# One step of differential attention to a slot, rotary products in rotating PSUM banks, and the retention key states of all heads together

**Profiler page.** One profiled execution on the slowest core, in us unless ns is written; L12 is line 12 of the kernel. 1 busy time (PEld: TensorE's weight loads), 2 busy tenths in 40 slices (PEclk: granted clock), 3 DMA queues, 4 the chain that ended last, 5 costly groups with the idle time before them and its releaser, 6 DMA issues.

```text
span 1695.0 us, 25842 instructions
## 1 busy us (share of the span) xinstructions
PE 1541.5 (91%) x9974; PEld 1355.4 (80%) x9974; DVE 931.7 (55%) x1484; ACT 733.8 (43%) x1255; POOL 121.4 (7%) x145
## 2 busy tenths in 40 slices
PE   6999989789999978997898899999997889989996
PEld 6999988578999966875677778888776677779996
DVE  5777777437777656655442335333416425446654
ACT  5444463454444554245433363222335235545443
POOL 3700000130000030001000000000000002010000
PEclk9999998899999989999998999999999999999998
DMA  8766543327777633521121123333222232224662
GB/s 289 227 194 199 186 162 102 125 81 245 236 245 236 199 100 122 177 88 36 38 75 50 52 73 100 110 102 106 93 87 87 64 102 71 67 78 150 206 208 101
DMA packets 74583, 223.23 MB, mean 132 GB/s; under 512 B 6656, under 2 KB 26112, under 8 KB 73856
## 3 DMA queue, kind: packets, MB, share of 16 engines
q1 hardware_dynamic: 54528, 195.20, 35.7%
q10 hardware_dynamic: 19968, 26.82, 4.9%
HBM read 220.94 MB, written 1.05 MB: 131 GB/s over the span
## 4 chain that ended last, share of the span: by engine, by line
PE 76%; DVE 10%; ACT 6%; DMA 5%; issue 2%; POOL 0%; SPq 0%; DVEq 0%; ACTq 0%
PE ps L479 63%; DMA ring<-stream 5%; PE ps L489 3%; DVE w_lo L413 2%; ACT w_hi L1112 2%; ACT area L1385 1%; PE ps L898 1%; PE ps L882 1%; DVE mod_junk L1618 1%; PE ps L939 1%; PE ps L956 1%; PE ps L919 1%; DVE area L1599 1%; DVE area L1968 1%; DVE area L2026 1%
## 5 line engine op out<-in xcount | busy, mean ns | idle before, releaser
L479 PE MATMUL ps<-hn_hi,w_hi 128*128 128x256 f32 (+1 forms) x1888 | 618.3, 327 | 51.4 <-DVE w_lo L413 18.4
L479 PE MATMUL ps<-hn_lo,w_hi 128*128 128x256 f32 (+1 forms) x1888 | 604.0, 320 | 0.0
L479 PE MATMUL ps<-hn_hi,w_lo 128*128 128x256 f32 (+1 forms) x1888 | 603.2, 319 | 0.0
L413 DVE TENSOR_TENSOR w_lo<-ring,w_hi 128x1024 fp32r<-128x1024 f32 (+1 forms) x331 | 394.3, 1198 | 342.2 <-ACT w_hi L1112 338.6
L1112 ACT ACTIVATE w_hi<-ring 128x1024 fp32r<-128x1024 f32 (+1 forms) x347 | 359.6, 1037 | 357.4 <-DMA ring<-stream 238.7
L479 PEld LDWEIGHTS ps<-hn_hi,w_hi 128*128 128x128 f32 x1888 | 366.2, 194 | 86.1 <-issue 30.3
L479 PEld LDWEIGHTS ps<-hn_lo,w_hi 128*128 128x128 f32 x1888 | 366.1, 194 | 25.8 <-issue 2.2
L479 PEld LDWEIGHTS ps<-hn_hi,w_lo 128*128 128x128 f32 x1888 | 365.7, 194 | 24.6
L1180 ACT ACTIVATE area<-ps 128x512 f32<-128x512 f32 (+1 forms) x148 | 72.7, 504 | 287.9 <-PE ps L479 283.7
L479 PE MATMUL ps<-area_r,w_hi 128*128 128x256 f32 (+1 forms) x512 | 118.4, 326 | 4.3 <-DVE w_lo L413 4.3
L479 PE MATMUL ps<-hid_hi,w_hi 128*128 128x256 f32 x352 | 99.4, 282 | 7.2 <-DVE w_lo L413 6.5
(11 more groups left out here) (308 smaller groups left out, 1670.2 us busy)
## 6 DMA issues: line engine op xcount, KB each, us to landing
ring<-stream SPq DMA_DIRECT2D x359, 512.0 KB, 3.7
mod_at<-mod_stream ACTq DMA_DIRECT2D x34, 512.0 KB, 5.2
area<-mod_stream ACTq DMA_DIRECT2D x12, 512.0 KB, 5.0
pk<-pack ACTq DMA_DIRECT2D x1, 1610.0 KB, 7.7
pk<-pack SPq DMA_DIRECT2D x1, 1549.0 KB, 12.3
h<-x_in SPq DMA_DIRECT2D x1, 1024.0 KB, 5.0
cond_at<-cond SPq DMA_DIRECT2D x2, 512.0 KB, 14.1
mod_at<-mod_stream SPq DMA_DIRECT2D x2, 512.0 KB, 12.4
```

Of the source, the lines that this page charges most:

```text
L413: eng.tensor_tensor(lo[:, 0:w], raw, hi[:, 0:w].bitcast(F32), ALU.subtract).then_inc(lo_ready[who], 1)
L479: m = pe.matmul(dst, w_, x_, start=(start and n == 0), stop=(stop and n == 2), skip_group_check=True)
```

**Starting point.**

| what | value |
|---|---|
| median of 3 runs | 1691.16 us (1690.33 to 1695.6) |
| profiled execution: its own time, span | 1696.71 us, 1695.0 us |
| mean granted TensorE clock | 0.962 |
| busy: PE, DVE, ACT, POOL | 1541.5, 931.7, 733.8, 121.4 us |
| chain that ended last, by engine | PE 76%, DVE 10%, ACT 6%, DMA 5% |

**Reference program.**

```python
def diff_attend(q, k, v, lam):
    s = jnp.einsum('bhmqd,bhmkd->bhmqk', q.astype(jnp.float32), k.astype(jnp.float32)) * (DIFF_DQK ** -0.5)
    p = jax.nn.softmax(s, axis=-1)
    a = p[:, :, 0] - lam * p[:, :, 1]
    return jnp.einsum('bhqk,bhkv->bhqv', a, v.astype(jnp.float32)).astype(v.dtype)

def second_block(x, c, ctx, c_ctx, w_mod, b_mod, g_pre, g_post, w_in, ...):
    for l in range(DEPTH_2):                      # 2 layers
        ...
        h = modulate(x, g_pre[l], shift, scale)
        hc = modulate(ctx, g_pre[l], shift_c, scale_c)
        ...
        # context: in the last layer only its retention keys and values and diff keys and values
        s_f = retention_final_state(crk, crv, log_gamma[0])   # sum_j gamma^(N-1-j) k_j v_j^T
        s_b = retention_final_state(jnp.flip(crk, 2), jnp.flip(crv, 2), log_gamma[1])
        ...
        rk_, rv_, dk_, dv_, rq_, rg_, dq_, dg_, mu_, mv_, mg_, mlog_ = split_cols(h @ w_in[l], IN_SIZES)
        rq = apply_rope(to_heads(rq_, RET_HEADS), cos_r, sin_r)
        rk = apply_rope(to_heads(rk_, RET_HEADS), cos_r, sin_r) * ret_scale
        ret_o, _, _ = bidir_retention(rq, rk, rv, log_gamma, s_f, s_b)
        o_ret = from_heads(rms_norm(ret_o)) * jax.nn.silu(rg_)
        dq = apply_rope(to_diff_heads(dq_), cos_d, sin_d)
        dk = apply_rope(to_diff_heads(dk_), cos_d, sin_d)
        diff_o = diff_attend_blocked(dq, k_all, v_all, lam)   # keys: context, then latent
        o_diff = from_heads(rms_norm(diff_o) * (1.0 - lam_init)) * jax.nn.silu(dg_)
        o_mlp = chunk_mlp(mu_, mv_, mg_, mlp_w_s[l], mlp_b_s[l])   # layer norm of mv_
        out = merge_branches(o_ret, o_mlp, o_diff, mlog_, w_branch_out[l], w_out[l])
        x = x + gate * rms_norm(out, g_post[l])
        ...
```

**Modification.**

- The four gate units (dg) move from the head into the first four slots, and differential attention gets one step to a slot in both layers, from slot 2 in layer 0 and slot 3 in layer 1; the decay tables move four slots later.
- The rotary products of retention (rk, and rq in layer 0) go into two of the rotating banks, and VectorE works in place in them, between attention steps, in place of after attention in banks 4 and 5.
- The retention keys of all four heads are turned in one slot into banks 4 and 5, scaled by ScalarE (two heads) and VectorE (two heads), and multiplied a slot later into banks 6 and 7; VectorE copies the states two heads at a time. The states are waited for by the second retention step, not the first.
- The silu of the retention gates is applied in place a slot after the last gate unit, not while the units are taken out of PSUM.
- The layer norm of the MLP's values stands ahead of the other steps of its slot on ScalarE and VectorE.
- In the head of layer 1, VectorE makes one low part more ahead of each rotary step; ScalarE prepares high parts earlier in three places, one of them at the gate weights of the first block (`pleg`).

```diff
--- before.py
+++ after.py
@@ -57,9 +57,11 @@
 
 
 
-HEAD_PARTS = [("dk", "dq", "dv", "dg"), ("dq", "rq", "dk", "dv", "dg")]
-SLOT_PARTS = [("rk", "rq", "rv", "rg", "mv", "mu", "mg"), ("rk", "rv", "rg", "mv", "mu", "mg")]
-ROPE_ORDER = [("dk", "dq", "rk", "rq"), ("dq", "rq", "dk", "rk")]
+HEAD_PARTS = [("dk", "dq", "dv"), ("dq", "rq", "dk", "dv")]
+SLOT_PARTS = [("dg", "rk", "rq", "rv", "rg", "mv", "mu", "mg"), ("dg", "rk", "rv", "rg", "mv", "mu", "mg")]
+EARLY_ROPES = [("dk", "dq"), ("dq", "rq", "dk")]
+RING_ROPES = [{8: "rk", 15: "rq"}, {11: "rk"}]
+DIFF_SLOT, STATE_SLOT = (2, 3), (20, 16)
 
 
 def stream_plan():
@@ -140,9 +142,14 @@
 BANK_USES += [(("wout", j), "dve") for j in range(KT)]
 BANK_USES += [(("plew", _j), "act") for _j in range(4)] + [(("pleg", _j), "act") for _j in range(KT)]
 for _l in range(LAYERS):
-    for _part in HEAD_PARTS[_l] + SLOT_PARTS[_l]:
+    for _n, _part in enumerate(HEAD_PARTS[_l] + SLOT_PARTS[_l]):
         _tiles, _who = (4 if _l == 0 else 2, "dve") if _part == "mv" else (4, "act")
-        BANK_USES += [((_part, _l, j), _who) for j in range(_tiles)]
+        for _j in range(4):
+            if _j < _tiles:
+                BANK_USES += [((_part, _l, _j), _who)]
+            _rope = RING_ROPES[_l].get(4 * (_n - len(HEAD_PARTS[_l])) + _j)
+            if _rope:
+                BANK_USES += [(("rope", _rope, _l, half), "dve") for half in range(2)]
     for _f in range(KT):
         BANK_USES += [(("mlog", _l, _b, _f), "act") for _b in range(3)]
...
@@ -177,13 +183,15 @@
 def head_steps(l):
 
     slots = [[] for _ in slot_units(l)]
+    for at, part in RING_ROPES[l].items():
+        slots[at].append(("rot", part))
     for hh in range(4):
-        slots[hh].append(("tables", hh))
+        slots[4 + hh].append(("tables", hh))
     for step in range(len(DIFF[l]) + 2):
-        slots[step // 2 if l == 0 else step].append(("diff", step))
-    for at, part in ((11, "rk"), (12, "rq")) if l == 0 else ((10, "rk"),):
-        slots[at].append(("rot", part))
-    first = 16 if l == 0 else 12
+        slots[DIFF_SLOT[l] + step].append(("diff", step))
+    first = STATE_SLOT[l]
+    slots[first - 1].append(("turn", 0))
+    slots[first].append(("states", 0))
     for step in range(len(RET[l]) + 2):
...
         states = cut(2, 4, P)
-        ktok = cut(2, 2, P)
+        ktok = aux[:, 4:8, :].rearrange("p (d b) n -> p d (b n)", d=2)
...
 
+            def rotate_ring(part, l):
+
+                wait_taken(pe, (part, l, 3))
+                for half in range(2):
+                    bank_free(pe, ("rope", part, l, half))
+                    for j in range(2):
+                        m = pe.matmul(bank(BANK["rope", part, l, half][0], T * j, T), c("rot128"),
+                                      retz[:, (0 if part == "rk" else 4) + 2 * half + j, 0:T], start=(j == 0), stop=True,
+                                      skip_group_check=True)
+                m.then_inc(s("ring_rotated"), 1)
+
...
+            def turn_keys(l):
+
+                pe.wait_ge(s("exps2"), 2 * DIFF_AT[l + 1])
+                wait_taken(pe, ("rope", "rk", l, 1))
+                for hh in range(4):
+                    for tt in range(2):
+                        pe.transpose(bank(4 + hh // 2, T * (hh % 2) + P * tt, P), retz[:, hh, T + P * tt:T + P * tt + P], c("ident")) \
+                            .then_inc(s("k_turned"), 1)
+
             def states_of(l):
 
+                pe.wait_ge(s("diff_scaled"), HEAD_AT[l + 1])
+                pe.wait_ge(s("attnT2"), DIFF_AT[l + 1])
                 for hh in range(4):
-                    n = 4 * l + hh
-                    for tt in range(2):
-                        if hh == 0 and tt == 0:
-                            pe.wait_ge(s("roped2"), roped_both(l, "r"))
-                            pe.wait_ge(s("diff_scaled"), HEAD_AT[l + 1])
-                        if hh > 0:
-                            pe.wait_ge(s("ktok_ready"), 8 * l + 2 * hh)
-                        pe.transpose(bank(4, P * tt, P), retz[:, hh, T + P * tt:T + P * tt + P], c("ident")) \
-                            .then_inc(s("k_turned"), 1)
-                    pe.wait_ge(s("ktok_ready"), 8 * l + 2 * hh + 2)
-                    if hh > 0:
-                        pe.wait_ge(s("states_ready"), n)
+                    pe.wait_ge(s(("ktok_act", "ktok_dve")[hh // 2]), 2 * l + hh % 2 + 1)
                     for dr in range(2):
                         for tt in range(2):
-                            m = pe.matmul(bank(5, P * dr, P), ktok[:, dr, tt, :], retv[:, 2 + tt, P * hh:P * hh + P],
-                                          start=(dr == 0 and tt == 0), stop=(tt == 1), skip_group_check=True)
+                            m = pe.matmul(bank(6 + hh // 2, T * (hh % 2) + P * dr, P), ktok[:, dr, T * hh + P * tt:T * hh + P * tt + P],
+                                          retv[:, 2 + tt, P * hh:P * hh + P],
+                                          start=(hh % 2 == 0 and dr == 0 and tt == 0), stop=(tt == 1), skip_group_check=True)
                     m.then_inc(s("states_done"), 1)
 
             def ret(l, step):
                 nr = len(RET[l])
-                if step == 0:
-                    states_of(l)
                 if step < nr:
                     n, (st, hh) = RET_AT[l] + step, RET[l][step]
-                    if step == 0:
-                        pe.wait_ge(s("states_ready"), 4 * l + 4)
+                    if step == 0 and l == 0:
+                        wait_taken(pe, ("rope", "rq", l, 1))
+                    if step == 0 and l == 1:
+                        pe.wait_ge(s("roped2"), ROPES["rq", l] + 1)
+                    if step == 1:
+                        pe.wait_ge(s("states_ready"), 2 * l + 2)
...
                     rotate4("dq", l)
-                for j in range(4):
-                    project2(("dg", l, j), l, tok)
...
                         elif kind == "rot":
-                            rotate4(step, l)
+                            rotate_ring(step, l)
+                        elif kind == "turn":
+                            turn_keys(l)
+                        elif kind == "states":
+                            states_of(l)
                         elif kind == "ret":
                             ret(l, step)
...
             hn_high(3)
+            prepare(("pleg", 0))
             root(3, bank(6, 0, T), T, sumsq_ready, 4, D, s("ctx_rstd"), T)
...
 
-            def states_of(l):
-                for hh in range(4):
+            def scale_keys(l):
+
+                act.wait_ge(s("k_turned"), 8 * l + 4)
+                for hh in range(2):
                     for tt in range(2):
-                        act.wait_ge(s("k_turned"), 8 * l + 2 * hh + 2)
-                        if hh > 0:
-                            act.wait_ge(s("states_done"), 4 * l + hh)
                         for dr in range(2):
-                            m = act.activation(ktok[:, dr, tt, :], bank(4, P * tt, P), ACT.Copy,
+                            m = act.activation(ktok[:, dr, T * hh + P * tt:T * hh + P * tt + P], bank(4, T * hh + P * tt, P), ACT.Copy,
...
+
+            def ret_gates(l):
+
+                wait_taken(act, ("rg", l, 3))
+                for j in range(4):
+                    v = retz[:, 8 + j, 0:(2 * T if l == 0 else T)]
+                    act.activation(v, v, ACT.Silu).then_inc(s("ret_gated"), 1)
+                root_table()
...
             def ret(l, step):
                 nr = len(RET[l])
-                if step == 0:
-                    states_of(l)
                 if step < nr and RET[l][step][0] == 0:
                     n, (st, hh) = RET_AT[l] + step, RET[l][step]
                     k = 4 * l + hh
+                    if hh == 0:
+                        act.wait_ge(s("states_done"), 4 * l + 4)
...
                     take_part("dq", (0, 1))
+                    prepare(("dq", l, 2))
                     ctx_squares(range(4))
                     take_part("dq", (2, 3))
+                    prepare(("rq", l, 0))
...
                     take(("dv", l, tt), diffv[:, tt, :], tokens=BW, unit=("dv", l, 3))
-                for j in range(4):
-                    take(("dg", l, j), diffz[:, 8 + j, 0:tok], ACT.Silu, tokens=tok)
-                root_table()
                 if l == 0:
                     act.wait_ge(s("lay_dve"), 3)
                 for slot, name in enumerate(slot_units(l)):
                     prepare(name)
                     part, j = name[0], name[2]
-                    if l == 0 and slot == 0:
+                    if l == 0 and slot == 4:
                         act.wait_ge(s("mod_used"), MODS)
+                    if part == "dg":
+                        take(name, diffz[:, 8 + j, 0:tok], ACT.Silu, tokens=tok)
+                        if slot >= DIFF_SLOT[l]:
+                            root_table()
...
                     if part == "rg":
-                        take(name, retz[:, 8 + j, 0:tok], ACT.Silu, tokens=tok)
```

(122 more changed lines are left out.)

**Outcome.** The edit saved 3.0% of the run time.

The kernel after takes 1642.29 us (median of 4 runs, 1639.84 to 1643.13) against 1692.28 us for the kernel before (now four runs, 1690.33 to 1695.60), a ratio of 0.970 with a 95% interval of 0.968 to 0.972: 50 us faster, where 35 were forecast. The mean granted clock rose from 0.962 to 0.973, TensorE's busy time fell from 1541.5 to 1518.1 us at the same number of matmuls.

What follows compares the result with a forecast made beforehand. TensorE sets the time, losing it in waits for short VectorE and ScalarE steps. Gains 14 + 9.9 + 3.5 + 9 + 3 + 6 = 45, less 10, give 35 us less: 1656 us, 8 in 10 between 1639 and 1680.

Steps and rivals of the forecast that it cites:

- 39 us of waits: TensorE waits said to go: exponentials and probabilities 14, key states 9.9, values 3.5, low parts 9, gate weights 3.
- Two steps to a slot: Layer 0 attention: one step per slot ends waits for exponentials (9.1 us) and combined probabilities (4.9), 14 us less.
- The key states: Retention key states: they lose their head-by-head ping-pong, 9.9 us less.
- The rotary order in layer 1: Low parts standing behind VectorE's rotary work in layer 1: 9 us credited of 17.1 us of waits.
- The layer norm of the values: Normalizing the values ahead of the retention step takes off most of a 4.5 us wait, say 3.5.
- The gate units of the first block: First block: splitting its gate weights earlier brings about 3 us, near the 2.36 us step on the chain.
- The clock: TensorE's granted clock, 0.91 in a window of these waits: fuller work should return 6 us, an estimate.
- The 10 us taken back: Costs: rotary products between attention steps (about 3.7 us each time), a silu pass, line 919's wait after each second slot.
- the separate silu pass over the retention gates: ScalarE, retention gates: an added ACT pass over 4 tiles, booked as a cost within the 10 us.
- The way to the other side: Layer 0: each of 18 slots waits some 3 us for its own step's chain, 54 us, time 1700; slower given 0.07.

**Why the prediction was right in its direction and low in its size.**

The prediction said that TensorE sets the time, that the change removes waits of TensorE and no matmuls, that 39 us of waits and 6 us by a higher clock go and 10 come back, 35 us in all. It was 50. The mechanism held. The term for the clock was mis-sized, which is nearly the whole miss, and one step, the gate units of the first block, failed.

**The main cause.** The change takes waits, and the slow matmuls behind them, off TensorE. From the last norm of the first block to the end TensorE does the same 5152 matmuls before and after. The window of that stretch, first of the kernel before, then of the kernel after (us, busy time of PE, PEld, DVE, ACT and POOL, PE clock, DMA share, GB/s):

```profile
600.00:1695.00 1095.00, 991.02 (x5152) 832.57 (x5152) 523.12 (x849) 452.03 (x785) 46.15 (x46) 0.95 0.30 97
596.00:1641.30 1045.30, 968.63 (x5152) 816.03 (x5152) 529.52 (x867) 447.97 (x776) 47.14 (x46) 0.97 0.31 102
```

TensorE's idle time fell from 104.0 to 76.7 us, by 27, and its busy time for the same matmuls from 991.0 to 968.6, by 22, as the granted clock rose from 0.95 to 0.97. Four parts carry it. Putting two attention steps to a slot back in layer 0 alone lengthened that layer's stretch up to retention by 17 to 21 us. Putting the key states back to one head after the other, with all else equal, cost 21.7 us (1673.12 against 1651.47 us; 18.8 by the stretches of the traces). Putting the rotary work of layer 1's head back in front of the low part that TensorE needs next cost 11 to 12.5 us of its stretch. Putting the layer norm of the values back behind the retention step cost 4.4 us in layer 0 and nothing in layer 1, by the trace. The sum is above 50; that the parts work on one another, as the silu below does, may be why, but no run puts two of the four back together. The medians of the same four kernels moved by more, 28, 22, 17 and 10 us (the first, third and fourth against 1641.02 us, the kernel after run once more), and what they have above the stretches lies in code that is alike and is not explained. No run undid alone the move of the differential gate units into the slots, or that of the rotary products into the rotating banks.

**Two steps to a slot: forecast 14 us, measured 17 to 21.** The forecast summed the idle times of two waits (9.1 and 4.9 us). They did go. With two steps to a slot put back TensorE was idle for 12 us more in that stretch, near the forecast, and busy for 5 to 7 us more with the same matmuls.

**The key states: forecast 9.9 us, measured about 20.** The row that was read is TensorE's idle time ahead of the state matmuls, in both layers. It leaves out that the matmuls themselves ran slowly between the waits: in layer 0, 32 of them took 1.16 + 3 x 2.08 = 7.4 us head by head and 3.57 us in one run. The granted clock is 0.50 over each group of 2.08 us, the lower of TensorE's two levels (1.2 and 2.4 GHz), and 1.00 over the 3.57 us. The first unit behind them took 6.11 us and not 5.46. The whole stretch, 14.1 us against 0.87 + 3.57 us, would have been the better row to read; a wait list counts the idle half of a ping-pong. With the states put back TensorE was idle for 11.2 us more and busy for 8.3 us more. The slow half differs from execution to execution: in layer 1 of the kernel before only the last head's group was slow (2.09 us, the others 1.16).

**The rotary order in layer 1: forecast 9 us, measured 11 to 12.5.** Right in place and cause: 7 to 8 us of it are idle time, and the rest is slower matmuls behind the waits, which the forecast had in another term.

**The layer norm of the values: forecast 3.5 us, measured 4.4 by the trace.** The wait came back at its old size, 4.5 us. The median moved by 10 us (1651.18 us against the 1641.02), so the size rests on one trace.

**The gate units of the first block: forecast 3 us less, measured 1.2 us more.** This step failed. The forecast was that a high part made earlier for these units takes off the step of GpSimd's low part, 2.36 us on the chain. From the last norm to the first unit of the second block it took 49.3 us before and 50.1 to 51.6 us in all nine profiles that have the earlier split. The chain after (start us, us, what), and in the timeline (start us, us, engine, line, operation, shapes, count, idle before and its releaser) two of TensorE's waits and what GpSimd and VectorE did ahead of the second:

```profile
611.53 1.28 ACT L1204
612.83 0.38 ACT area L1204
613.21 0.95 ACT w_hi L1136
...
614.23 2.36 POOL w_lo L421
```

```profile
605.27 0.39 PE L487 MATMUL ps<-hn_hi,w_hi 128*128 128x256 f32 x1 [1.11 <-POOL w_lo L421]
616.63 0.58 PE L487 MATMUL ps<-hn_hi,w_hi 128*128 128x256 f32 x1 [8.22 <-POOL w_lo L421]
```

```profile
602.84 2.38 POOL L421 TENSOR_TENSOR w_lo<-ring,w_hi 128x1024 fp32r<-128x1024 f32 x1 [12.21 <-ACT w_hi L1136]
603.61 2.29 DVE L2005 SCALAR_TENSOR_TENSOR area<-hc,amp,rstd 128x256 f32<-128x256 f32 x2 [0.63 <-ACT rstd L1125]
```

The third unit came early, at 605.27 us, and the wait of 7.2 us that had stood ahead of it moved to the fourth, as 8.2 us. TensorE goes on 3.8 us later after the norm than before (616.63 - 596.40 against 616.86 - 600.42). Of these, 1.7 us are a table load of 1.28 us and a copy of 0.38 on ScalarE, which had come after the high part of that unit and now stand ahead of it. The other 2.1 us come earlier: the new high part stands ahead of a root on ScalarE, so that VectorE starts its next pair of operations 0.7 us later, and the pair takes 2.29 us where it took 0.87, while GpSimd makes the third unit's low part beside it. (Another operation of VectorE, of one shape, took 0.43 us without GpSimd at work and 2.40 beside it.) TensorE has one unit less to do then, 2.6 us (25.2 us to the end of the square sums against 27.8). No run undid this part alone; the reading is that of the two traces.

**The clock: forecast 6 us as a term of its own, measured about 22.** This is the term that was too small. The waits, 39 us less the 10 taken back, come to 29, and TensorE's idle time fell by 27. That these two come so near is in part luck, as the 3 us of the gate units did not come and the silu among the 10 was no cost. The busy time of the same matmuls fell by 22 and not by the 6 forecast. It came inside the other terms: 5 to 7 us with the two steps, 8 with the key states, 3 to 5 with the rotary order. The 6 had been estimated from one window at a clock of 0.91.

**The 10 us taken back: partly of the wrong sign.** TensorE's wait for the squares of a finished attention head, which it sums, did grow, from 15.2 to 20.8 us, its longest to 4.6, in the slot in which VectorE does the rotary products of the queries first; moving those by one slot shortened that layer's stretch by 4 to 7.5 us in one trace, though the median did not move (1641.40 against 1641.02 us). But the separate silu pass over the retention gates, booked as a cost, is a gain: with the silu done while the gates are taken, and all else as after, the kernel took 1651.47 us, 8 to 10 us more. With one step to a slot the attention reaches into the slots of the retention gates, where it did not before, so that silu's table loads of 1.28 us would stand in front of the exponentials. The pass, a slot later, does them beside a unit. It protects the gain of the spread more than it makes one. The Trainium skill's page "ScalarE: Activation LUTs", section "Table sets: the hidden batching unit", says to do all calls of one table set before those of another; the runs agree, as four silu calls in one go (1641.02 us) cost less than four among exponentials (1651.47 us).

**The way to the other side** that the prediction named, that each slot waits for its own step's chain by some 3 us, did not come: only each second slot waits, 12 times in all, 1.7 us in the mean.

**What to carry to other kernels.**

Where TensorE and another engine take turns on small tiles, read the whole stretch from the first transpose to the next large product, not the sum of the waits: here the listed waits were half of what it cost, and the matmuls between them ran at half the clock. Two steps that need one another's results belong in two slots with a large product between them, and whatever then comes to stand beside them on ScalarE or VectorE (a table load, a rotary product) has to be placed again. By two traces of the first block, a high part made earlier only moved TensorE's wait on to the next unit: it helps only if that unit's comes earlier too.

**What the runs showed of the hardware.**

The same matmuls behind the same wait run at different clocks from one execution to the next. In the kernel after and in the one with only the layer norm moved, which are alike in this stretch, TensorE's idle time ahead of the head's sum of squares is 1.84 us in both, behind the same work; the timelines (start us, us, engine, line, operation, count, idle before and its releaser) and windows, first of the kernel after:

```profile
760.38 1.05 PE L938 MATMUL ps<-area,pk 128*128 128x256 f32 x2 [1.84 <-ACT area L1423]
760.87 0.99 PE L487 MATMUL ps<-hn_hi,w_hi 128*128 128x512 f32 x1
```

and of the one with the layer norm moved:

```profile
763.26 0.70 PE L938 MATMUL ps<-area,pk 128*128 128x256 f32 x2 [1.84 <-ACT area L1423]
763.61 0.59 PE L487 MATMUL ps<-hn_hi,w_hi 128*128 128x512 f32 x1
```

```profile
737.00:777.00 40.00, 38.16 (x182) 28.28 (x182) 22.71 (x47) 26.15 (x46) 7.59 (x9) 1.00 0.21 66
```

The unit behind the wait took 6.73 us in the one and 5.50 us in the other, and the granted clock of the 40 us was 0.96 and 1.00. In layer 1, from the first attention step to the retention scores, seven profiles with the same code there except for the placing of the silu took 95.9 us (twice), 97.5 (twice) and 99.1 us (three times): one, two or three units at about 7.0 us in place of 5.47. The Trainium skill's page "TensorE: Matmul & The Clock Gate", section "Part 1: The HAM clock gate (the "warmup" mystery)", says that the count of slow matmuls at a kernel's start varies between runs of one kernel; these traces show the same in the middle of one. So a part that is worth 5 us cannot be told by one median of four here; it has to be read in its own stretch, in more than one trace.
